# Recurrence with its state products in a row, the latents' norm on four columns, and the second pair's last query tile behind the state products

### What does this kernel compute?

```python
EPS = 1e-6

def rms_norm_2(x, g):
    xf = x.astype(jnp.float32)
    return (xf * lax.rsqrt(jnp.mean(jnp.square(xf), axis=-1, keepdims=True) + EPS) * g).astype(x.dtype)

# hgrn2, one chunk
def step(state, inp):
    qc, kc, vc, gc = inp
    bcum = jnp.cumsum(gc, axis=2)
    o_inter = jnp.einsum('bhtk,bhkv->bhtv', qc * jnp.exp(bcum), state)
    ...
    o_intra = jnp.einsum('bhts,bhsv->bhtv', scores, vc)
    b_last = bcum[:, :, -1:, :]
    new_state = (jnp.exp(b_last[:, :, 0, :])[..., None] * state
                 + jnp.einsum('bhsk,bhsv->bhkv', kc * jnp.exp(b_last - bcum), vc))
    return new_state, o_inter + o_intra

# second_block
a = dsa_attention(q_a..., rms_norm_2(c_kv, kv_norm_g[l]), q_idx..., k_idx, w_idx, rel_bias, w_uk[l], w_uv[l])
a = a * jax.nn.silu(gate_a)
r = hgrn2(q_h, f_h, i_h, lb_all[l])
r = rms_norm_2(r, hgrn_norm_g[l]).reshape(B, E, HGRN_WIDTH) * jax.nn.silu(gate_h)
y = jnp.concatenate([a, r], axis=-1) @ w_out[l]
```

### What does the change do?

Within a pair, the first chunk's output is followed by two small products (`v2` or `kh`), by the four state products in a row and by a projection of 512 columns (`f` tile 3 in the first pair; in the second `qa` tile 3, the last query tile, which stood among the fillers of the levels); only then come the outputs of chunks 1 to 3. The states in between are kept in `hk`. The first pair's sum of squares stands behind the projection `hq` 2, the second pair's among the scores of the attention's first unit. The forget gates of the second pair and the outputs of the first get buffers of their own. The latents' mean square is taken as four single columns instead of a 512-column product with ones; the values are scaled while they are drained, and `c_turn` turns the four columns' inverse into rows for the latents themselves. Rounds of the search are no longer put next to the last level of either pair, nor between the steps of `CLOSED`, and their weights are spread up to the second pair's last level but one.

```diff
@@ -149,38 +149,45 @@
     return [rows[len(rows) * k // n:len(rows) * (k + 1) // n] for k in range(n)]
 
 
-def heads_steps(g, pair, fillers, beside):
+def level_steps(g, pair, fillers):
 
     yield ("begun", g, pair)
     for lev in range(len(LEVELS) + 1):
         yield from fillers[lev]
         yield ("level", g, pair, lev)
-    if pair == 0:
-        yield ("c_sq", g)
+
+
+def chunk_steps(g, pair, turning, adding):
+
     yield ("decayed", g, pair)
-    for b in range(BG):
-        yield ("chunk", g, pair, b)
-        yield from beside[b]
-    yield ("h_norm", g, pair)
+    yield ("o_h", g, pair, 0)
+    yield from turning
+    yield from [("u_h", g, pair, b) for b in range(BG)]
+    yield from adding
+    yield from [("o_h", g, pair, b) for b in range(1, BG)]
 
 
 def plain_steps(g):
 
-    kh = [[("kh", g, b)] for b in range(BG)]
-    v2 = [[("v2", g, b)] for b in range(BG)]
-    gate_h = [[("c", g)]] + [[("gate_h", g, j)] for j in range(3)]
+    kh = [("kh", g, b) for b in range(BG)]
+    v2 = [("v2", g, b) for b in range(BG)]
     norm = {k: [(k, g - 1)] if g > 0 else [] for k in ("2mean", "2square", "2var", "2scale", "2store")}
     first, last = spread(index_rows(g, (0, 1)), 4), spread(index_rows(g, (2, 3)), 4)
     yield from [("ki", g), *norm["2mean"], ("qi", g, 0), ("qi", g, 1), *norm["2square"], ("wi", g), ("f", g, 0), *norm["2var"], *first[0],
                 *norm["2scale"], ("f", g, 1), *first[1], ("hq", g, 0), *norm["2store"], *first[2], ("hq", g, 1), *first[3]]
-    yield from heads_steps(g, 0, [[("i", g, b)] + last[b] for b in range(BG)] + gate_h, v2)
-    yield from [("f", g, 2), ("h_inverse", g, 0), ("f", g, 3), ("h_turn", g, 0), ("hq", g, 2), ("hq", g, 3), ("gate_h", g, 3)]
-    yield from heads_steps(g, 1, [[("qa", g, j)] for j in range(4)] + [[("gate2", g, j)] for j in range(4)], kh)
...
-
-WEIGHT_OF_STEP = {"f": 7.0, "hq": 7.0, "gate_h": 7.0, "gate2": 7.0, "qa": 7.0, "c": 7.0, "level": 2.0, "chunk": 3.0,
-                  "decayed": 2.0, "h_norm": 3.0, "v2": 1.0}
-UNWEIGHTED = (("gate_h", 3), ("hq", 3), ("qa", 0))
+    yield from level_steps(g, 0, [[("i", g, b)] + last[b] for b in range(BG)]
+                           + [[("c", g)], [("gate_h", g, 0), ("c_sq", g)], [("gate_h", g, 1)], [("gate_h", g, 2)]])
+    yield ("f", g, 2)
+    yield from chunk_steps(g, 0, v2[0:2], [("f", g, 3)])
+    yield from v2[2:4] + [("c_turn", g), ("hq", g, 2), ("h_norm", g, 0), ("hq", g, 3), ("h_inverse", g, 0), ("gate_h", g, 3)]
+    yield from level_steps(g, 1, [[], [("gate2", g, 0), ("h_turn", g, 0)]] + [[("gate2", g, j)] for j in range(1, 4)]
+                           + [[("qa", g, j)] for j in range(3)])
+    yield from chunk_steps(g, 1, kh[0:2], [("qa", g, 3)] + kh[2:4])
+
+
+WEIGHT_OF_STEP = {"f": 7.0, "hq": 7.0, "gate_h": 7.0, "gate2": 7.0, "qa": 7.0, "c": 7.0, "level": 2.0, "h_norm": 1.0}
+UNWEIGHTED = (("gate_h", 3), ("hq", 3), ("qa", 3))
+CLOSED = ("decayed", "o_h", "u_h", "v2", "kh", "c_sq", "c_turn", "h_inverse")
 
 
 def weight_of_step(st):
...
     st, after = plain[n], plain[n + 1]
-    return any(a[0] == "c_sq" or (a[0] == "level" and a[2] == 0 and a[3] == len(LEVELS)) for a in (st, after)) \
-        or (st[0] == "level" and st[2] == 0 and st[3] == len(LEVELS) - 1)
+    return any(a[0] == "level" and a[3] == len(LEVELS) for a in (st, after)) or (st[0] == "level" and st[3] == len(LEVELS) - 1)
 
...
     passed, r = 0.0, 0
...
             passed += weight_of_step(st)
-            due = 0 if held(plain, n) else 2 * ROUNDS if st[0] not in ("decayed", "chunk", "v2", "kh") else 1
+            due = 0 if held(plain, n) or st[0] in CLOSED else 2 * ROUNDS
             while due > 0 and r < 2 * ROUNDS and passed >= (r + 0.5) * total / (2 * ROUNDS):
...
     if kind == "decayed":
         return [("kd_t", *step[1:], b) for b in range(BG)]
-    if kind == "chunk":
-        return [("o_h", *step[1:]), ("u_h", *step[1:])]
+    if kind == "c_turn":
+        return [("c_t", g)]
     if kind == "h_norm":
         return [("h_sq", *step[1:])]
...
+            + ([("h_norm", g, 1)] if u == 0 else []) + [("exp", u)]
 
     for u in range(LEAD[g]):
         yield from scores(u)
-        if u == 0 and g >= 2:
-            yield ("heads", g)
+        if u == 0:
+            yield ("h_inverse", g, 1)
+            if g >= 2:
+                yield ("heads", g)
     for u, (i, p) in enumerate(units):
...
+        def forget_of(g, pair):
+
+            return he_of(g)[0] if pair else hf
+
+        def outputs_of(pair):
+
+            return hb if pair else qa[:, 0:2, :]
+
+        def squares_of_heads(pair):
+
+            return hk if pair else qa[:, 2:4, :]
+
+        def state_of(pair, e, b):
+
...
 
+            def gates_and_roots(g, pair):
+
+                gates = y_of(g)[:, 4:7, :] if pair == 0 else y_of(g)[:, 7, :]
+                for j in (range(3) if pair == 0 else (3,)):
+                    wait_drained(act, "gate_h", g, j)
+                A_(gates, gates, ACT.Silu).then_inc(gates_made, 1)
+                wait_tile(act, "h_sq", g, pair)
+                if 2 * g + pair > 0:
+                    act.wait_ge(heads_inverse, 2 * g + pair)
+                drains(A_(head_std[:].rearrange("p e b -> p (e b)"), bank("h_sq", g, pair)[:, 0:2 * BG], ACT.Sqrt,
+                          scale=1.0 / P, bias=eps[:, 0:1]), "h_sq", g, pair)
+
             for g in range(G):
                 he = he_of(g)
...
+                            act.wait_ge(c_inverse, g)
...
-                        drains(A_(v2[:, BG * g + st[2], :], bank(*st)[:], ACT.Copy), *st)
+                        act.wait_ge(c_inverse, g + 1)
+                        drains(A_(v2[:, BG * g + st[2], :], bank(*st)[:], ACT.Copy, scale=c_inv[:, st[2]:st[2] + 1]), *st)
                     elif kind == "qa":
                         wait_tile(act, *st)
...
                         wait_tile(act, *st)
@@ -1201,25 +1238,19 @@
                             wait_tile(act, "kd_t", g, pair, b)
                             drains(A_(kd_t[:, b // 2, (b % 2) * 256:(b % 2) * 256 + 256], bank("kd_t", g, pair, b)[:, 0:256],
                                       ACT.Copy), "kd_t", g, pair, b)
-                    elif kind == "chunk":
+                    elif kind == "o_h":
                         pair, b = st[2], st[3]
-                        wait_tile(act, "o_h", g, pair, b)
-                        drains(A_(hb[:, :, b * P:(b + 1) * P], bank("o_h", g, pair, b)[:, 0:256].rearrange("p (e t) -> p e t", e=2),
-                                  ACT.Copy, scale=P ** -0.5), "o_h", g, pair, b)
+                        o_heads = outputs_of(pair)
+                        wait_tile(act, *st)
+                        drains(A_(o_heads[:, :, b * P:(b + 1) * P], bank(*st)[:, 0:256].rearrange("p (e t) -> p e t", e=2),
+                                  ACT.Copy, scale=P ** -0.5), *st)
+                        if b == BG - 1:
+                            for a in range(BG):
+                                wait_drained(act, "o_h", g, pair, a)
+                            wait_drained(act, "u_h", g, pair, BG - 1)
+                            A_(squares_of_heads(pair), o_heads, ACT.Square).then_inc(o_squared, 1)
                     elif kind == "h_norm":
-                        pair = st[2]
...
-                            wait_drained(act, "o_h", g, pair, b)
-                        A_(hk, hb, ACT.Square).then_inc(o_squared, 1)
-                        gates = y_of(g)[:, 4:7, :] if pair == 0 else y_of(g)[:, 7, :]
-                        for j in (range(3) if pair == 0 else (3,)):
-                            wait_drained(act, "gate_h", g, j)
-                        A_(gates, gates, ACT.Silu).then_inc(gates_made, 1)
-                        wait_tile(act, "h_sq", g, pair)
-                        if 2 * g + pair > 0:
-                            act.wait_ge(heads_inverse, 2 * g + pair)
...
 
+                f = forget_of(g, pair)
                 for e in range(2):
                     h = 2 * pair + e
                     wait_drained(dve, "f", g, h)
-                    step(dve, V.tensor_scalar(hf[:, e, :], hf[:, e, :], lb[:, 1, h:h + 1], lb[:, 0, h:h + 1], ALU.mult, ALU.add))
-                step(dve, V.tensor_scalar(hk, hf, -1.0, 1.0, ALU.mult, ALU.add))
-                V.tensor_scalar(hf, hf, 1e-19, None, ALU.max).then_inc(f_made, 1)
+                    step(dve, V.tensor_scalar(f[:, e, :], f[:, e, :], lb[:, 1, h:h + 1], lb[:, 0, h:h + 1], ALU.mult, ALU.add))
+                if pair == 0:
+                    step(dve, V.tensor_scalar(hk, f, -1.0, 1.0, ALU.mult, ALU.add))
+                V.tensor_scalar(f, f, 1e-19, None, ALU.max).then_inc(f_made, 1)
+
+            def keeps(g):
+
+                dve.wait_ge(f_made, 2 + 2 * g + 1)
+                wait_tile(dve, "o_h", g, 0, BG - 1)
+                step(dve, V.tensor_scalar(hk, forget_of(g, 1), -1.0, 1.0, ALU.mult, ALU.add))
 
             def sums(g, pair):
...
                         wait_drained(dve, *st)
```

(128 more changed lines are left out.)

17 lines of the change are left out of this document (10 added, 7 removed).

### Where does the old version spend its time?

How to read it: one execution, slowest core, us unless ns; L and a number is a source line. 1 busy time by engine, 2 the same in 40 slices (tenths; PEclk the granted TensorE clock), 3 DMA queues, 4 the chain that set the end, 5 groups by cost and what they waited for, 6 DMA issues and landing times.

```text
span 3726.0 us, 45663 instructions
## 1 busy us (share of the span) xinstructions
PE 3439.0 (92%) x17264; PEld 1836.2 (49%) x17264; DVE 1975.7 (53%) x4860; ACT 1350.3 (36%) x2565; POOL 413.3 (11%) x445
## 2 busy tenths in 40 slices
PE   7999999999999999999989989999898898797887
PEld 3344544454455445445554445744445643445653
DVE  3406722662274337335561567716777616878752
ACT  1212202221132213123241455514765515766551
POOL 0001011002100210011121101111011111010100
PEclk9999999999999999989989999999898999998999
DMA  5121013002300210141103210031110031110002
GB/s 181 53 68 63 1 62 119 18 7 74 119 2 24 88 65 1 46 154 56 60 24 110 74 51 26 24 111 61 50 43 1 24 116 46 49 54 1 1 17 75
DMA packets 72058, 206.27 MB, mean 55 GB/s; under 512 B 6392, under 2 KB 7968, under 8 KB 71584
## 3 DMA queue, kind: packets, MB, share of 16 engines
q1 hardware_dynamic: 63504, 187.61, 15.1%
q10 hardware_dynamic: 8336, 15.74, 1.1%
HBM read 185.75 MB, written 17.58 MB: 55 GB/s over the span
## 4 chain that ended last, share of the span: by engine, by line
PE 75%; DVE 11%; ACT 7%; issue 5%; DMA 1%; SPq 0%; POOL 0%; ACTq 0%; DVEq 0%; POOLq 0%
PE bank L1879 40%; PE o_acc L1999 6%; PE bank L1982 6%; PE bank L2228 3%; PE bank L1989 3%; PE bank L2109 3%; PE bank L2240 2%; PE o_acc L2254 2%; PE bank L2141 2%; ACT prob_t L1112 2%; ACT pt_last L1112 1%; PE bank L2080 1%; DVE tmp L1588 1%; PE bank L1910 1%; PE bank L1916 1%
## 5 line engine op out<-in xcount | busy, mean ns | idle before, releaser
L1879 PE MATMUL bank<-group_even,weights 128*128 128x512 f32 x1376 | 606.9, 599 | 18.6 <-DMA weights<-in_w_in_kv 12.9
L1879 PE MATMUL bank<-group_odd,weights 128*128 128x512 f32 x1376 | 607.2, 598 | 6.2 <-ACT tmp L1098 6.2
L1879 PE MATMUL bank<-y_all,weights 128*128 128x512 f32 x1024 | 443.3, 595 | 12.8 <-DVE y_all L1439 6.0
L1879 PEld LDWEIGHTS bank<-group_even,weights 128*128 128x128 f32 x1376 | 262.2, 193 | 339.3 <-issue 339.1
L1879 PEld LDWEIGHTS bank<-group_odd,weights 128*128 128x128 f32 x1376 | 262.0, 192 | 328.0 <-issue 327.7
L1057 ACT ACTIVATE probs<-probs,stat 128x512 f32<-128x512 f32 x256 | 181.7, 711 | 422.4 <-DVE stat L1352 422.4
L1879 PEld LDWEIGHTS bank<-y_all,weights 128*128 128x128 f32 x1024 | 194.5, 191 | 259.2 <-issue 242.2
L1999 PEld LDWEIGHTS o_acc<-lat,val 128*128 128x128 f32 x2048 | 240.7, 196 | 44.4 <-issue 40.3
L1999 PE MATMUL o_acc<-lat,val 128*128 128x128 f32 x2048 | 250.2, 282 | 7.9 <-DVE lat L1417 7.8
L1982 PE MATMUL bank<-k_nope,q_nope 128*32 128x512 f32 x2048 | 233.0, 595 | 0.0
L1403 DVE CUSTOM_DVE_ANT_0 probs<-bank,mask 128x512 f32<-128x512 f32 x256 | 161.4, 687 | 101.3 <-PE bank L1989 101.3
(11 more groups left out here) (382 smaller groups left out, 5050.3 us busy)
## 6 DMA issues: line engine op xcount, KB each, us to landing
weights<-in_w_in SPq DMA_DIRECT2D x101, 512.0 KB, 3.5
weights<-in_w_in_q SPq DMA_DIRECT2D x64, 512.0 KB, 3.4
weights<-in_w_out SPq DMA_DIRECT2D x64, 512.0 KB, 3.5
weights<-in_w_i SPq DMA_DIRECT2D x20, 512.0 KB, 3.5
group_even<-in_x_t SPq DMA_DIRECT2D x8, 1024.0 KB, 7.8
group_odd<-in_x_t SPq DMA_DIRECT2D x8, 1024.0 KB, 9.0
group_even<-x_t SPq DMA_DIRECT2D x8, 1024.0 KB, 8.4
group_odd<-x_t SPq DMA_DIRECT2D x8, 1024.0 KB, 7.9
```

The costliest lines, as they stand in the source:

```text
L1879: ins = M(bank(*name)[:], ring[n % SLOTS][:, k * P:(k + 1) * P], rhs[:, k, :], start=(k == 0), stop=(k == chunks - 1))
```

### How long did it take before?

| | before |
|---|---|
| median of 3 runs | 3724.75 us (3723.52 to 3727.62) |
| profiled execution, own time | 3727.84 us |
| its span | 3726.0 us |
| PE (TensorE matmul) busy | 3439.0 us (92%) |
| DVE (VectorE) busy | 1975.7 us (53%) |
| ACT (ScalarE) busy | 1350.3 us (36%) |
| POOL (GpSimd) busy | 413.3 us (11%) |
| chain that ended last | PE 75%, DVE 11%, ACT 7%, issue 5%, DMA 1% |

### What was predicted before the run?

TensorE's waits on other engines were taken as the bound: 44 + 8 + 8 - 4 - 12 = 44 us gained, lowered to 38 for waits returning at the first selection, giving 3687 us, between 3663 and 3712.

### Faster or slower?

The kernel now needs 1.4% more time.

The changed kernel takes 3776.66 us (median; 3772.36 to 3777.7), the kernel before 3725.55 us. The ratio is 1.0136 with a 95% interval of 1.0123 to 1.0149: about 51 us slower, where 38 us faster were forecast.

The account below looks back on a forecast made before the run.

Parts of the forecast that it names:

- The waits for the squares, for the state and between the value products: TensorE's waits of 32.2, 11.7 and 9.0 us around the recurrence, 52.9 us in all; about 44 us expected to go.
- the 32.2 us ahead of the squares: TensorE's wait over the whole run for the squares of the heads' outputs, to be summed later, behind other work.
- The 9.0 us: TensorE's wait over the whole run between the value products of the chunks, counted in the 52.9 us.
- No round stands ahead of the last level and of the decayed keys: Ahead of the decayed keys' transposes, where TensorE waited 23.6 us: about 8 us expected to go.
- the sum: The forecast's total over the whole kernel: 44 + 8 + 8 - 4 - 12 = 44 us gained.
- The squeezed rounds: Top-k rounds no longer beside the chunks, with VectorE already busy: 12 us added at the level waits.
- 8 us from a faster clock: TensorE works at half pace after the longest stops; 8 us expected to be gained over the four groups.
- The way to a slower kernel: Denser rounds make VectorE or ScalarE limit every level in groups 1 to 3, some 20 us each; slower 0.06.

### Why was the prediction wrong?

**The main cause.** The kernel became 51 us slower (3776.7 against 3725.6 us), where 38 us less were forecast. The change lets the top-k rounds that fall due around the last level come out in one heap of eight half-rounds, and its new order of steps puts that heap just ahead of the copies of the decayed keys. ScalarE goes through its steps in the list's order: in group 3 it is at sign tests for 21 us before it makes 1.18 us of copies, the banks stay full, and TensorE stops for 12.35, 17.12 and 20.54 us in groups 1 to 3, 50.0 us in all, where it had not waited before. That the place of the heap, and not the amount of rounds, makes the loss is shown in the old order: with the new rule for the rounds and the old order of steps the kernel took 3721.5 us, the kernel before 3724.4, and with the same eight half-rounds moved ahead of the decayed keys 3769.5 us. In the changed kernel the price is less sharply known: the old rule for the rounds gave 3739.5 instead of 3776.7 us, 37 us, but it also thins the rounds at the levels; and with only the heap moved, to behind the first pair's state products, the kernel took 3759.6 us, 17 us less, because there it stands ahead of other drains.

**The second cause.** Moving the last query tile behind the second pair's state products leaves that pair's first level without a projection ahead of it. That level needs a chain that starts when `hq` 2 is made. The timeline of ScalarE in group 3 of the kernel after shows its pieces: the logarithm (L1190), six sign tests from 3320.24 to 3328.24 (the three half-rounds behind `hq` 2, L1134), the first pair's gates and root with a table load (L1158, L1162), and the exponential that the level reads (L1151). Two products on VectorE follow (the second, L1709, starts at 3336.91 and takes 0.69 us), and TensorE starts again at 3337.65:

```profile
3313.25 1.06 ACT L1190 ACTIVATE probs<-y_all 128x1024 f32<-128x1024 f32 x1 [5.84 <-PE bank L1927]
...
3320.24 1.15 ACT L1134 ACTIVATE prob_t<-index,mids 128x1024 bf16<-128x1024 f32 x1 [4.02 <-DVE mids L1651]
...
3328.24 1.47 ACT L1158 ACTIVATE y_all<-y_all 128x1536 f32<-128x1536 f32 x1
3329.72 1.28 ACT L1162 ACT_TABLE_LOAD   x1
3331.02 0.27 ACT L1162 ACTIVATE head_std<-bank,eps 128x8 f32<-128x8 f32 x1
...
3333.70 1.28 ACT L1151 ACT_TABLE_LOAD   x1
3335.00 1.06 ACT L1151 ACTIVATE y_all<-y_all 128x1024 f32<-128x1024 f32 x1
```

Two projections (14 us) cover it, where before there were three behind `hq` 2. The stops are 4.67, 6.25, 7.42 and 8.92 us in groups 0 to 3, 27 us in all. Rounds are part of the chain but not the whole of it: group 0, in which ScalarE tests no signs, stops for 4.67 us too. The gates and the root came into this stretch with the later sum of squares; no run shows what they cost there. With a projection put back ahead of the level, taken from behind the second pair's state products, the changed kernel took 3761.0 us, 16 us less; with the old rule for the rounds as well 3720.7 us, 19 us less than with that rule alone. The Trainium skill, "ScalarE: Activation LUTs", section "What ACT_TABLE_LOAD costs", gives about 1.28 us for a load, and the trace agrees with 1.28 us; the drain of about 1.38 us that it adds is not in these rows, where the next function starts 1.30 us behind the load's start.

Point by point:

- *The waits for the squares, for the state and between the value products, 52.9 us, lose 44 us.* They lost 52, but the gain failed, because a wait of TensorE was taken for time that a reordering gives back. 19 of the 32.2 us ahead of the squares were rounds on ScalarE: the new rule alone, in the old order, takes them away, rounds delay the levels and the heads' scales instead, and the time stays where it was (ratio 0.9992). And with the state products in a row and both causes above undone, 29.2 us stand ahead of the projection `hq` 2, which waits for the copies of the outputs, and these in group 3 stand behind four half-rounds. The gain measured for what is then left of the change is 5.6 us (3720.7 against 3726.3). The 9.0 us were also misread: they are one wait per group ahead of the first value product, ahead of which the source of the kernel before has TensorE wait for the normalised latents (`c_normed`); not the reordering but the new norm, which scales the values while they are drained, removes that condition.
- *No round stands ahead of the last level and of the decayed keys, which takes 8 us off the wait for these keys.* This is the step that cost most. The wait itself fell by 14.6 us, but the premise was false for the first pair: I read `held` as taking rounds away from a place and didn't ask at which step they come out. The step list answers that without any run: eight of 48 half-rounds landed directly ahead of the decayed keys, whose copies on ScalarE free four banks, and the 50.0 us of stops that follow stand in no term of the sum.
- *The squeezed rounds cost 12 us at the levels.* The levels' waits rose by 57 us, from 15.4 to 72.6. 27 us of it is the second pair's first level, which the prediction did not look at: it took the moved query tile as free. The other 30 us go with the denser rounds: with the projection put back these waits are 48.6 us under the new rule and 21.3 us under the old one. In the old order the new rule added 23 us of such waits, and the time stayed the same.
- *8 us from a faster clock.* TensorE's busy time fell by 7.1 us, near the forecast, but as a balance: the sums of squares went from 21.8 to 15.8 us and the chunks' outputs and state products from 81.7 to 70.1, while the level products went from 131.6 to 145.1 us. Behind the new stops TensorE is slow as well: the projection behind the stop of 5.13 us took 9.90 us, against 7.03 us for an undisturbed one. The mean granted clock over the span, which counts the stops too, fell from 0.962 to 0.956.
- *The way to a slower kernel: denser rounds limit every level, near 3735 us.* The side was right and the mechanism not: the new rule alone, with that density, gave 3721.5 us.

What stays open: the norm on four columns was not run alone, nor was the later place of the sums of squares; together with the state products in a row they are worth the 5.6 us under the old rule for the rounds. What the reordering is worth with no rounds between the first pair's state products and the copies of its outputs was not run.

### What carries over to other kernels?

When a rule that spreads side work over the steps of a schedule is changed, print the resulting list for every engine and look at what has piled up and what stands right behind the pile: side work in one engine's order is cheap behind a step that nobody waits for and costs nearly its whole length ahead of a drain that frees banks (some 46 to 48 us here for rounds that were merely moved). A wait of the busiest engine is a gain only if the work that it waits for gets shorter or is covered; if it stands for another engine's queue, it can turn up at the next step that needs that engine, as the 29.2 us ahead of a later projection did here. Before a filler is taken from in front of a step, measure the chain which that filler covers.

### What did the runs show of the hardware?

An engine's busy time does not show whether its order holds up another. ScalarE is busy for 1350.3 us before and 1350.8 us after, 36% of either span, and is nevertheless what TensorE waits for in the longest stops. A long stop is also paid twice. Ahead of the stop of 20.54 us the granted clock was 1.00, in the passes right behind it 0.50, and the same two passes take 2.05 instead of 1.10 us. Behind 8.92 us sixteen level products take 3.78 us, against 1.95 us at a level that ran without a wait.
